# The first layer's opening by chunks: one modulation pair and one row-wise weight tile at a time, four projections as plain fp32 matmuls

**Trace summary.** One profiled execution on the slowest core, in us unless ns is written; L12 is line 12 of the kernel. 1 busy time (PEld: TensorE's weight loads), 2 busy tenths in 40 slices (PEclk: granted clock), 3 DMA queues, 4 the chain that ended last, 5 costly groups with the idle time before them and its releaser, 6 DMA issues.

```text
span 3214.2 us, 64278 instructions
## 1 busy us (share of the span) xinstructions
PE 3124.6 (97%) x27018; PEld 3047.6 (95%) x27018; DVE 2486.0 (77%) x3828; ACT 1774.4 (55%) x2727; POOL 3.0 (0%) x6
## 2 busy tenths in 40 slices
PE   6989999998999999999999999999999999998999
PEld 6889999998999999989999989999979999997999
DVE  8998899999887766896676577667667667679766
ACT  4556655666564545674454556455455455467544
POOL 0000000000000000000000000000000000000000
PEclk8999999999999999999999999999999999999999
DMA  7457578544757455536555535556544555553553
GB/s 292 160 171 252 188 270 310 172 149 157 246 175 232 162 190 189 163 122 201 188 183 189 189 127 190 187 177 197 187 142 161 187 189 184 190 184 107 181 188 127
DMA packets 164352, 598.97 MB, mean 186 GB/s; under 512 B 18240, under 2 KB 18272, under 8 KB 163936
## 3 DMA queue, kind: packets, MB, share of 16 engines
q1 hardware_dynamic: 164064, 594.86, 55.7%
HBM read 593.74 MB, written 1.05 MB: 185 GB/s over the span
## 4 chain that ended last, share of the span: by engine, by line
PE 83%; DVE 12%; ACT 2%; issue 2%; DMA 1%; SPq 0%; DVEq 0%; ACTq 0%
PE ps L503 26%; PE ps L505 26%; PE ps L504 26%; DVE wlo L462 3%; PE ps L516 1%; PE ps L510 1%; PE ps L511 1%; ACT whi L450 1%; DVE fa L1883 1%; PE ps L1457 0%; ACT h L2062 0%; DMA land<-w_ada 0%; DMA land<-w_in 0%; DVE land L669 0%; DVE tmps L702 0%
## 5 line engine op out<-in xcount | busy, mean ns | idle before, releaser
L505 PE MATMUL ps<-h,wlo 128*128 128x256 f32 x5184 | 1449.5, 280 | 0.0
L503 PE MATMUL ps<-h,whi 128*128 128x256 f32 x5136 | 1444.6, 281 | 2.3 <-DVE wlo L462 1.2
L504 PE MATMUL ps<-h,whi 128*128 128x256 f32 x5136 | 1435.9, 280 | 0.3 <-issue 0.3
L462 DVE TENSOR_TENSOR wlo<-land,whi 128x1024 fp32r<-128x1024 f32 (+1 forms) x1026 | 1216.6, 1219 | 199.4 <-ACT whi L450 197.9
L450 ACT ACTIVATE whi<-land 128x1024 fp32r<-128x1024 f32 (+1 forms) x1026 | 1031.7, 1047 | 211.9 <-PE ps L505 182.2
L505 PEld LDWEIGHTS ps<-h,wlo 128*128 128x128 f32 x5184 | 976.4, 188 | 0.0
L503 PEld LDWEIGHTS ps<-h,whi 128*128 128x128 f32 x5136 | 967.6, 188 | 5.3 <-DVE wlo L462 3.1
L504 PEld LDWEIGHTS ps<-h,whi 128*128 128x128 f32 x5136 | 967.6, 188 | 1.2 <-issue 0.5
L505 PE MATMUL ps<-y,wlo 128*128 128x256 f32 x1472 | 411.4, 280 | 0.0
L504 PE MATMUL ps<-y,whi 128*128 128x256 f32 x1472 | 411.4, 280 | 0.0
L503 PE MATMUL ps<-y,whi 128*128 128x256 f32 x1472 | 411.4, 279 | 0.0
(11 more groups left out here) (488 smaller groups left out, 3210.2 us busy)
## 6 DMA issues: line engine op xcount, KB each, us to landing
land<-w_gu SPq DMA_DIRECT2D x352, 512.0 KB, 3.5
land<-w_dn SPq DMA_DIRECT2D x176, 512.0 KB, 3.5
land<-w_in SPq DMA_DIRECT2D x136, 512.0 KB, 3.7
land<-w_ada SPq DMA_DIRECT2D x96, 512.0 KB, 4.5
land<-w_up SPq DMA_DIRECT2D x88, 512.0 KB, 4.0
land<-hg_in SPq DMA_DIRECT2D x64, 512.0 KB, 3.5
land<-w_down SPq DMA_DIRECT2D x44, 512.0 KB, 4.1
land<-ple_gate SPq DMA_DIRECT2D x32, 512.0 KB, 4.2
```

Of the source, the lines that this page charges most:

```text
L462: dve.tensor_tensor(w.lo, g.slot(n), w.hi.bitcast(F32), ALU.subtract).then_inc(*D_("w_lo", n))
L503: pe.matmul(out, w.hi, x.hi, start=first, stop=False, skip_group_check=skip)
L504: pe.matmul(out, w.hi, x.lo, start=False, stop=False, skip_group_check=skip)
L505: return pe.matmul(out, w.lo, x.hi, start=False, stop=last, skip_group_check=skip)
```

**Timings so far.**

| | before |
|---|---|
| time, median of 3 runs | 3215.72 us (3215.25 to 3219.33) |
| span of the profiled execution | 3214.2 us |
| busy: TensorE matmuls | 3124.6 us (97%) |
| busy: VectorE | 2486.0 us (77%) |
| busy: ScalarE | 1774.4 us (55%) |
| DMA, mean | 186 GB/s |
| chain that ended last | TensorE 83%, VectorE 12%, ScalarE 2%, issue 2%, DMA 1% |

**Task.**

```python
c_act = jax.nn.silu(c)
for l in range(DEPTH):
    mod = (c_act @ w_ada[l] + b_ada[l])[:, None, :]
    shift1, scale1, gate1, shift2, scale2, gate2 = jnp.split(mod, N_MOD, axis=-1)
    x = x + gate1 * token_mixing(x, shift1, scale1, ...)
...
def token_mixing(x, shift, scale, ...):
    h = rmsnorm(x, g_pre) * (1.0 + scale) + shift
    proj = h @ w_in
    (da_q, da_k, da_v, mla_cq, mla_ckv, mla_kr,
     sc_u, sc_b, sc_c, cf_in, gates) = jnp.split(proj, split_idx, axis=-1)
    ...
    cf_a, cf_g = jnp.split(cf_in, 2, axis=-1)
    u = cf_a * jax.nn.sigmoid(cf_g)
    u = causal_dwconv(u, cf_conv) + cf_conv_b
    u = jax.nn.silu(layernorm(u, cf_ln_g, cf_ln_b))
```

**Change tried.** The head of the load order becomes `x`, the row `c` broadcast to all partitions, `consts`, and then for each chunk k one scale tile, one shift tile and one tile of `w_lead`, the 128 rows k of the 1024 columns that the four projections `cf:0` to `cf:3` use. Per chunk, VectorE reduces two modulation tiles, makes that chunk's gain and shift, and scales the chunk; ScalarE adds the shift in place and also rounds the chunk to its high part for later; TensorE multiplies the fp32 chunk with the fp32 weight tile directly, into four banks (3 to 6) that it accumulates over all chunks. The 8 tiles of these projections are no longer split. The row of silu(c), doubled, comes from tanh on the broadcast row. Squares are added up by VectorE before TensorE sums them over partitions. All other modulation reductions keep their place behind the weights and take a factor of 0.5 against the doubled row. Other hunks add waits, or branches that are switched off by `WHOLE = ((), ())` and `WHOLE_LATENT = (False, False)`.

```diff
         name, i, kind = g.order[n]
         w = g.slot(n)
         dve.wait_ge(*landed(g, n))
-        if i == 0:
-            dve.wait_ge(*W("crow", 1))
-        dve.scalar_tensor_tensor(w, w, 1.0, g.crow[:, :], ALU.mult, ALU.mult, accum_out=g.mod[:, i:i + 1]).then_inc(
+        if i == 8:
+            dve.wait_ge(*W("crow"))
+        dve.scalar_tensor_tensor(w, w, 0.5, g.crow[:, :], ALU.mult, ALU.mult, accum_out=g.mod[:, i:i + 1]).then_inc(
             *D_("ada", i))
-        if i % 8 == 7:
+        if i % 8 == 7 and i >= 16:
             a, b = i - 7, PARAM_COLS["b_ada"] + i - 7
             dve.wait_ge(*W("ada", i))
             dve.tensor_tensor(g.mod[:, a:a + 8], g.mod[:, a:a + 8], g.par[:, b:b + 8], ALU.add).then_inc(*D_("mod", i // 8))
...
 
 def start_scalar(g, act):
     D_, W = g.m.done, g.m.when
-    c = PARAM_COLS["c"]
-    act.wait_ge(*W("params"))
-    act.activation(g.small[:, 570:578], g.par[:, c:c + 8], ACT.Exp, scale=-1.0).then_inc(*D_("c_exp"))
+    act.preload_act_table_set(GATE_TABLE)
+    act.wait_ge(*W("crow_in"))
+    act.activation(g.fa1[:, 0:TILE], g.crow[:, :], ACT.Tanh, scale=0.5).then_inc(*D_("crow_tanh"))
+
+
+def masks_scalar(g, act):
+    D_, W = g.m.done, g.m.when
     act.wait_ge(*W("consts"))
     act.activation(g.causal[:, 0:128], g.C("ident", 0, 128), ACT.Copy)
     act.activation(g.causal[:, 128:256], g.C("mask", 0, 128), ACT.Copy).then_inc(*D_("causal"))
-    row_scalar(g, act)
-
-
-def row_scalar(g, act):
-
-    D_, W = g.m.done, g.m.when
-    for b in range(2):
-        act.wait_ge(*W("crow_rows", b))
-        act.activation(g.crow[:, b * 512:(b + 1) * 512], g.ps[b][:, :], ACT.Copy).then_inc(*D_("crow", b))
 
 
 def start_vector(g, dve):
-    D_, W, S_, L_ = g.m.done, g.m.when, g.m.step, g.m.last
-    c, s = PARAM_COLS["c"], g.small[:, 570:578]
-    a = PARAM_COLS["cf_conv"]
+    D_, W = g.m.done, g.m.when
+    a, b = PARAM_COLS["cf_conv"], PARAM_COLS["b_ada"] + 8
     dve.wait_ge(*W("params"))
     dve.tensor_scalar(g.par[:, a:a + 248], g.par[:, a:a + 248], 0.5, None, ALU.mult).then_inc(*D_("cf_taps"))
-    dve.wait_ge(*W("c_exp"))
-    dve.tensor_scalar(s, s, 1.0, None, ALU.add).then_inc(*D_("c_plus"))
-    dve.wait_ge(*W("c_plus"))
-    dve.reciprocal(s, s).then_inc(*D_("c_sig"))
-    dve.wait_ge(*W("c_sig"))
-    dve.tensor_tensor(g.sc[:, 0:8], g.par[:, c:c + 8], s, ALU.mult).then_inc(*D_("c_silu"))
+    dve.tensor_scalar(g.sc[:, 0:8], g.par[:, b:b + 8], 1.0, None, ALU.add).then_inc(*D_("gain_1", "m0"))
+    dve.wait_ge(*W("crow_tanh"))
+    dve.scalar_tensor_tensor(g.crow[:, :], g.fa1[:, 0:TILE], 1.0, g.crow[:, :], ALU.add, ALU.mult).then_inc(*D_("crow"))
 
 
 def start_tensor(g, pe):
     D_, W = g.m.done, g.m.when
-    pe.wait_ge(*W("c_silu"))
+    sq = squares_buffer(g, "m0")
     pe.wait_ge(*W("consts"))
-    for b in range(2):
-        pe.wait_ge(*W(*g.banks.use(b, "crow", b)))
-        for k in range(4):
-            c = g.sc[:, 4 * b + k:4 * b + k + 1].broadcast_to([128, 128])
-            mm = pe.matmul(g.ps[b][:, k * 128:(k + 1) * 128], c, g.C("ident", 0, 128), start=True, stop=True)
-        mm.then_inc(*D_("crow_rows", b))
-    squares_tensor(g, pe, "m0")
+    pe.wait_ge(*W(*g.banks.use(MISC, "newton", "m0", 0)))
+    pe.wait_ge(*W("squares", "m0", 3))
+    for c in range(2):
+        mm = pe.matmul(g.ps[MISC][:, 0:T], g.C("ones", 0, 128), xk(sq, c), start=c == 0, stop=c == 1)
+    mm.then_inc(*D_("sumsq", "m0"))
 
 
 def squares_buffer(g, st):
...
-        early_scalar(g, act, st, lay, shift)
+        rough_scalar(g, act, (st,), ("sumsq", st), g.t(8)[:, 0:T])
+        masks_scalar(g, act)
+        for k in range(8):
+            s = xk(xr, k)
+            act.wait_ge(*W("shift_column", k))
+            act.wait_ge(*W("normed", st, k))
+            act.activation(s, s, ACT.Identity, bias=shift_column(g, lay, shift, k)).then_inc(*D_("h_whole", st, k))
+            act.wait_ge(*W("h_whole", st, k))
+            act.activation(g.h.chunk(k).hi, s, ACT.Copy).then_inc(*D_("h_hi", st, k))
+        return
+    early_scalar(g, act, st, lay, shift)
     rough_scalar(g, act, (st,), ("sumsq", st), g.t(8)[:, 0:T])
-    if st == "m0":
-        split_scalar(g, act, 4)
     for k in range(8):
         act.wait_ge(*W("normed", st, k))
         act.activation(g.h.chunk(k).hi, xk(xr, k), ACT.Identity, bias=shift_column(g, lay, shift, k)).then_inc(
             *D_("h_hi", st, k))
-    if st != "m0":
-        split_scalar(g, act, g.ahead["act"] + 4)
-        for j, i in LEAD_ORDER:
-            lead_scalar(g, act, st, j, i)
+    split_scalar(g, act, g.ahead["act"] + 4)
+    for j, i in LEAD_ORDER:
+        lead_scalar(g, act, st, j, i)
 
 
...
 
+def rows_vector(g, dve, st):
+
+    D_, W = g.m.done, g.m.when
+    xr, v, r, A = g.fa1[:, 0:2048], g.small[:, 0:T], g.small[:, T:2 * T], g.small[:, 560:568]
+    gain, b = PARAM_COLS["g_pre_mix"], PARAM_COLS["b_ada"]
+    for p in (1, 2, 3):
+        squares_vector(g, dve, st, p)
+    for k in range(9):
+        if k < 8:
+            modulation_vector(g, dve, g.index["w_lead", k])
+            if k == 0:
+                var_vector(g, dve, st)
+                rsqrt_vector(g, dve, (st,), r, v, g.t(8)[:, 0:T], g.t(8)[:, T:2 * T])
+                dve.wait_ge(*W("gain_1", st))
+            dve.wait_ge(*W("ada", k))
+            dve.tensor_scalar(A[:, k:k + 1], g.mod[:, 8 + k:9 + k], g.sc[:, k:k + 1], g.par[:, gain + k:gain + k + 1], ALU.add,
+                              ALU.mult).then_inc(*D_("gain", st, k))
+            dve.tensor_tensor(g.mod[:, k:k + 1], g.mod[:, k:k + 1], g.par[:, b + k:b + k + 1], ALU.add).then_inc(
+                *D_("shift_column", k))
+            if k == 0:
+                dve.wait_ge(*W("factor", st))
+                dve.wait_ge(*W("x_in"))
+            dve.wait_ge(*W("gain", st, k))
+            dve.scalar_tensor_tensor(xk(xr, k), xk(g.x, k), A[:, k:k + 1], r, ALU.mult, ALU.mult).then_inc(
+                *D_("normed", st, k))
+        if k:
+            h = g.h.chunk(k - 1)
+            dve.wait_ge(*W("h_hi", st, k - 1))
+            dve.tensor_tensor(h.lo, xk(xr, k - 1), h.hi.bitcast(F32), ALU.subtract).then_inc(*D_("h", st, k - 1))
+
+
+def rows_tensor(g, pe, st, banks):
+
+    D_, W = g.m.done, g.m.when
+    for j, bank in enumerate(banks):
+        pe.wait_ge(*W(*g.banks.use(bank, "cfu", st, j)))
+    for k in range(8):
+        n = take_whole(g, pe, "w_lead", k)
+        w = g.slot(n)
+        pe.wait_ge(*W("h_whole", st, k))
+        for j, bank in enumerate(banks):
+            for i in range(2):
+                a = j * T + i * 128
+                mm = pe.matmul(g.ps[bank][:, i * T:(i + 1) * T], w[:, a:a + 128], xk(g.fa1, k), start=k + i == 0, stop=k == 7,
+                               skip_group_check=True)
+        mm.then_inc(*D_("tile", n))
+    pe.wait_ge(*W("h", st, 7))
+
...
     a, gc = lay * 48 + scale, PARAM_COLS[gname] + lay * 8
     if st == "m0":
-        modulation_vector(g, dve, g.index["w_ada", 12])
-        var_vector(g, dve, st)
-        modulation_vector(g, dve, g.split[0])
+        rows_vector(g, dve, st)
+        return
     dve.wait_ge(*W("mod", lay * 6 + max(shift, scale) // 8))
     dve.tensor_scalar(A, g.mod[:, a:a + 8], 1.0, None, ALU.add).then_inc(*D_("gain_1", st))
     dve.wait_ge(*W("gain_1", st))
     dve.tensor_tensor(A, A, g.par[:, gc:gc + 8], ALU.mult).then_inc(*D_("gain", st))
-    if st != "m0":
-        early_vector(g, dve, st, a - scale + shift, A)
-        var_vector(g, dve, st)
+    early_vector(g, dve, st, a - scale + shift, A)
...
     out:0 out:1 out:2 out:3 end:0
-    norm:0 split:1 cf:0 split:2 cf:1 split:5 cf:3 cf:2 split:1 tables:0 split:2 lam:0 tables:1 split:5 qk:0 split:2
...
+    norm:0 cf:0 cf:1 split:4 cf:3 cf:2 split:1 tables:0 split:2 lam:0 tables:1 split:5 qk:0 split:2 qk:1 mla:0 split:1
...
-    norm:0 split:3 cf:0 split:2 tables:0 split:1 cf:1 split:3 conv:0 conv:1 cf:3 conv:2 split:1 cf:2 split:2 tables:1
...
+    norm:0 cf:0 tables:0 cf:1 split:3 conv:0 conv:1 cf:3 conv:2 split:1 cf:2 split:2 tables:1 conv:3 split:3 conv:4
...
-MIX = [engine_steps(MIX_TENSOR[lay], MIX_SCALAR[lay], MIX_VECTOR[lay], TILED, {("cf", LEAD): 3} if lay else ())
+MIX = [engine_steps(MIX_TENSOR[lay], MIX_SCALAR[lay], MIX_VECTOR[lay], TILED, {("cf", LEAD): 3} if lay else {("cf", j): 3 + j for j in range(4)})
...
-            lead_tensor(g, pe, [mix_projection(st, lay, *s) for s in lead], g.h, chunks("h", st))
+            rows_tensor(g, pe, st, [s[2] for s in sorted(lead)])
...
+        "c_row": np.asarray(i["c"]).reshape(1, 1024),
+        "w_lead": np.ascontiguousarray(np.asarray(i["w_in"])[0][:, sum(WIN[CF0:CF0 + 4], [])].reshape(8, 128, TILE)),
...
 
-    out.append(("consts", 0, "consts"))
-    out.extend(("w_ada", i, "mod") for i in range(16))
-    out.insert(7, ("xT", 0, "xT"))
+    out += [("xT", 0, "xT"), ("c_row", 0, "c_row"), ("consts", 0, "consts")]
+    for k in range(8):
```

(136 more changed lines are left out.)

77 lines of the change are left out of this document (41 added, 36 removed).

**Effect.** New time over old: 1.0033, so close to no change.

| | before | after |
|---|---|---|
| time, median of 7 runs | 3217.97 us (3215.25 to 3219.33) | 3228.88 us (3223.53 to 3229.61) |
| ratio to before | | 1.0033, 95% interval 1.0023 to 1.0042 |
| span of the profiled execution | 3214.2 us | 3227.1 us |

The medians differ by 10.9 us, the two profiled executions by 12.9 us: a span is 1.8 us shorter than the time of its run, so the profiled execution of the kernel after is a median one, and that of the kernel before is about 2 us faster than its median. From the page of the kernel after: the span, the first rows of the busy times, and the chain that ended last.

The account below looks back on a forecast made before the run. It took VectorE to be as full as TensorE from 42.4 us, with TensorE idling later. Gains of 7 and 3.4 us plus some closed idle, less 2.5 and 5.5, were put at -5 us: 3211 us, 8 in 10 between 3202 and 3221.

Parts of the forecast that it names:

- VectorE would come out ahead: First layer's VectorE: splits saved and later passes hidden were to outweigh a later norm and waiting; change put at -5 us.
- The forecast's doubt: Opening: doubted that TensorE's 9 us lead arrives, since VectorE is as full as TensorE from 42.4 us (19.84 of 20.60).
- TensorE's head start: After the four opening projections: TensorE would resume near 52.5 us, 9 us ahead of the kernel before.
- 7 us of splits: VectorE, opening: eight splits of 1.18 us drop out, six of them after 42 us, saving 7 us.
- three later modulation passes: VectorE, later: about three modulation passes ride behind the busy stretch, a gain of 3.4 us.
- a later norm: VectorE, opening: it would end its norm 2.5 us later than before.
- 5.5 of waiting: VectorE after the norm: it waits some 5.5 us for TensorE's end and for the first split.
- some idle time closed: VectorE, later windows: some of its 2 us of idle per 20 us would close.
- TensorE's resumption: Next projection after the fp32 matmuls: about 3.5 us wait for tanh and two splits, so TensorE resumes near 52.5 us.
- the forecast's terms, 20 + 27.5 + 3: Opening fp32 matmuls: start near 20 us, 64 x 0.43 = 27.5 us, some 3 us for half clock; end near 49.
- The named way to the slow side: Opening: TensorE's clock stays at half, projections end at 75 instead of 62, kernel about 3229 us; slower overall got 0.15.

**Why the prediction was wrong.**

The forecast was 3211 us, a gain of 5; the kernel lost 10.9 us, to 3228.88, outside the range up to 3221.

- **Main cause, not foreseen: TensorE's instructions moved in their blocks.** The forecast added up the first layer and put everything behind it at nothing, without a reason. But the new opening needs 180 instructions fewer on TensorE, so every later instruction stands elsewhere in the blocks of 256 in which the program is fetched. In the first HGRN mixer, which the change leaves alone, TensorE then stopped for 0.34, 2.71 and 1.01 us inside runs of 128x32 matmuls that wait for no engine, each time at a multiple of 256 instructions from the others, and once more, also at such a place, for 1.05 us; behind the longest stop it ran 5 us at a granted clock of 0.50, that is 1.2 GHz. Between 1338 and 1412 us this cost 6.3 us of the 12.9 by which the profiled executions differ. With 45 tiny matmuls, 180 instructions, added in idle time to the changed kernel, the stops were gone and the time fell from 3228.88 to 3222.08 us (against the kernel before, timed beside each, from 10.9 to 5.3 us above). A stop is a block that came late: at all 13 stops of this kind in the traces TensorE went on 1.27 to 1.56 us after the block's packet had landed, and it passed no boundary sooner. The place alone does not make a stop: in the kernel before, moved by 76 instructions to the same places, three of the four came back, without the longest, and cost 1.1 us. The Trainium skill, "Runtime: NRT & Kernel Launch", Instruction fetch mechanics, says that instructions come in 16 KiB blocks of 256 and that crossing a boundary is mostly hidden. The packets of 16,384 bytes and the spacing of the stops agree; the 2.71 us stop shows a boundary that is not hidden.
- **The step that failed within the first layer: VectorE would come out ahead.** The forecast's doubt was right: TensorE's head start does not arrive, because a delay of VectorE at 53 us is still there at 217 us. A 2.19 us fill on VectorE at 42.5 us, in the kernel before, was still 2.19 us of lateness at 217 us, and the kernel took 3221.84 against 3217.37 us. But VectorE's balance came out with the wrong sign. It was to gain 2.4 us (7 us of splits and 3.4 us of three later modulation passes, less 2.5 for a later norm and 5.5 of waiting), or 5 with some idle time closed, and it lost 1.9. The norm ended at 46.5 us (before: 42.1), so 4.4 us late and not 2.5; VectorE then stood idle 4.56 us for the plain fp32 matmuls. The later passes did bring what was forecast, lateness went from +2.6 us at 165 to -0.1 us at 182 us. But the gain was not kept: TensorE was still 1.5 us late at 188 us, VectorE then waited 1.0 us for it and 0.9 us for ScalarE in waits that the kernel before does not have, and at 217 us it was 1.9 us late. The idle time grew instead of closing.
- **TensorE's resumption was put too early.** Forecast 52.5, measured 56.75 us. For the end of the fp32 matmuls the forecast's terms, 20 + 27.5 + 3, add up to 50.5 us and not to the 49 that it states; measured were 50.6 us. The wait behind them was 5.85 us instead of 3.5, because the angle tables (3.6 us) stand ahead of the split in VectorE's list. With only that step moved into VectorE's idle time, TensorE resumed at 53.10 us, VectorE was 1.9 us ahead of before at 217 us instead of 1.9 behind, and the kernel took 3223.89 us, 6.5 us above the kernel before timed beside it instead of 10.9.
- **The rest of the first layer's loss: half clock at 218 to 229 us.** TensorE came out of a wait of 5.90 us at 218.38 us and ran at half clock until 229.08; before, a wait of 4.93 us was followed by 2.9 us of matmuls at half clock and then, behind a second wait, by full clock. Behind that second wait the same four matmuls took 1.62 us at a granted clock of 0.50 and 0.89 us at 1.00, and until 229 us TensorE, without any wait, fell back by 2.6 us. Lateness grew from 1.9 us at 217 to 4.8 at 258 us. What sets how long the half clock lasts was not found: filling the wait with 13 matmuls kept the clock there and lost it at the next wait (3221.23 us, against 3222.08 with the 45 tiny matmuls alone). Another 1.9 us came by 345 us; its cause stays open.
- **The named way to the slow side did not happen.** It had the 64 fp32 matmuls at half clock for 55 us and, by that, 3229 us. They took 29.4 us; that its time is close to the measured one is chance.

**What to carry to other kernels.**

Before a faster opening is priced, ask which engine sets the pace behind it, and count that engine's idle time as a cost: here 4.56 us of VectorE waiting, with 3.6 us of work at hand that could have stood in front. An engine list that has become shorter moves every later instruction in its fetch blocks, and a stage of many short matmuls can pay for it far away: when a trace shows a loss in an unchanged stage with "issue" idle inside a run, pad the program back to its old length before explaining it otherwise, with matmuls that are cheap where they stand.

**What the runs showed of the hardware that was not expected.**

- A boundary between instruction blocks can stop TensorE for up to 2.71 us. In the kernel after, at the stop that ends at 1370.52 us, the boundary stood 246 instructions into two runs of 128x32 matmuls without a pause, in the kernel before 66 into them, with no stop. The same boundary in the kernel before with 76 added instructions brought none, so the place is needed and does not suffice: there the block's packet had landed 5.1 us before TensorE came to it, at the 13 stops in the eight traces 1.27 to 1.56 us before TensorE went on.
- A plain fp32 matmul with 128 weight columns and two data columns took 0.43 us (19.36 us for 90 records, two to a matmul); with 32 weight and 32 data columns, at the same place, 90 records took 4.48 us. The trace records no granted clock for that stretch; the weight loads of the first took 333 ns, where 188 is the mean of the kernel's 128x128 loads at mostly full clock, so it was probably the lower level. A filler is not cheap because it has few data columns.
- How long TensorE stays at half clock behind the same wait varied from kernel to kernel, and the loss went with it. Behind the wait that ends near 217 us it was 3.4 us in the kernel before; 7.9 and 8.2 us in the changed kernel with 45 tiny matmuls added and in the kernel before with 76 more instructions, which lost 1.6 and 1.7 us between 217 and 258 us; and 10.7 to 11.2 us in four kernels, which lost 2.8 to 3.1 us. The length of the wait does not order them: 4.93 us were followed by 3.4, 8.2 and 11.2 us of half clock.
